# Gathers of the first table beside the products for q, and those products whole in single precision

**Profile.** One profiled execution on the slowest core, in us unless ns is written; L12 is line 12 of the kernel. 1 busy time (PEld: TensorE's weight loads), 2 busy tenths in 40 slices (PEclk: granted clock), 3 DMA queues, 4 the chain that ended last, 5 costly groups with the idle time before them and its releaser, 6 DMA issues.

```text
span 3469.1 us, 41660 instructions
## 1 busy us (share of the span) xinstructions
PE 3057.2 (88%) x16774; PEld 2350.4 (68%) x16774; DVE 2068.8 (60%) x3247; ACT 1020.1 (29%) x1924; POOL 1267.0 (37%) x1169
## 2 busy tenths in 40 slices
PE   7999999987787787777887878898888999999999
PEld 6788899986333333333333335788888988999998
DVE  1798746455677767645454454666667755566563
ACT  1001234442111111120000002444444543555553
POOL 0543232123555555545555553222222322221121
PEclk9999999998999889988898889999999999999999
DMA  4343344446999999989999996222222234444434
GB/s 163 137 155 137 140 182 183 158 146 267 408 421 421 421 421 418 418 352 423 421 421 422 421 421 267 98 98 98 98 98 98 105 114 171 159 162 165 160 146 146
DMA packets 118847, 837.89 MB, mean 242 GB/s; under 512 B 12928, under 2 KB 14976, under 8 KB 17920
## 3 DMA queue, kind: packets, MB, share of 16 engines
q0 software_dynamic: 73728, 536.90, 37.5%
q1 hardware_dynamic: 40320, 287.33, 22.2%
q10 hardware_dynamic: 4608, 10.99, 0.9%
HBM read 833.08 MB, written 2.10 MB: 241 GB/s over the span
## 4 chain that ended last, share of the span: by engine, by line
PE 61%; DMA 22%; DVE 8%; POOL 4%; ACT 3%; issue 2%; ACTq 0%; DVEq 0%; POOLq 0%
PE ps L718 61%; DMA float_at<-v_tab,float_at 21%; DVE float_at L1842 2%; POOL float_at L2551 1%; DVE float32r_at L1818 1%; DVE float_at L2299 1%; DVE float_at L2415 1%; DVE float_at L2355 1%; POOL float_at L2562 1%; POOL float32r_at L2495 1%; ACT float32r_at L1312 1%; DMA float_at<-x 0%; DVE float_at L2217 0%; DVE float_at L2282 0%; POOL float_at L2583 0%
## 5 line engine op out<-in xcount | busy, mean ns | idle before, releaser
L718 PE MATMUL ps<-float_at 128*128 128x512 f32 (+6 forms) x6612 | 1811.7, 441 | 353.4 <-DMA float_at<-v_tab,float_at 249.7
L718 PEld LDWEIGHTS ps<-float_at 128*128 128x128 f32 (+2 forms) x6612 | 1104.8, 196 | 1021.7 <-issue 625.1
L718 PE MATMUL ps<-float32r_at 128*128 128x256 f32 (+1 forms) x9952 | 1325.3, 292 | 18.9 <-POOL float32r_at L2495 8.9
L718 PEld LDWEIGHTS ps<-float32r_at 128*128 128x128 f32 x9952 | 1250.6, 193 | 51.3 <-issue 27.9
L2217 DVE CUSTOM_DVE_ANT_0 float_at<-float_at 128x2048 f32<-128x2048 f32 x256 | 583.6, 2291 | 392.5 <-DMA float_at<-u_tab,float_at 386.3
L1818 DVE TENSOR_TENSOR float32r_at<-float_at,float32r_at 128x512 fp32r<-128x512 f32 x629 | 532.7, 879 | 437.1 <-ACT float32r_at L1312 436.6
L2482 POOL TENSOR_TENSOR float32r_at<-float_at,float32r_at 128x512 fp32r<-128x512 f32 x223 | 299.2, 1344 | 1114.4 <-ACT float32r_at L1312 1114.4
L1312 ACT ACTIVATE float32r_at<-float_at 128x512 fp32r<-128x512 f32 x852 | 481.7, 620 | 252.4 <-PE ps L718 248.0
L2562 POOL DMA_INDIRECT float_at<-v_tab,float_at x256 | 377.7, 1476 | 479.8 <-PE ps L718 461.0
L2551 POOL DMA_INDIRECT float_at<-u_tab,float_at x256 | 334.7, 1308 | 113.2 <-issue 76.4
L1842 DVE SCALAR_TENSOR_TENSOR float_at<-float_at 128x256 f32<-128x256 f32 (+4 forms) x574 | 275.9, 542 | 13.2 <-POOL float_at L2583 11.6
(11 more groups left out here) (221 smaller groups left out, 1235.7 us busy)
## 6 DMA issues: line engine op xcount, KB each, us to landing
float_at<-weights SPq DMA_DIRECT2D x272, 1024.0 KB, 4.8
float_at<-u_tab,float_at POOLq DMA_INDIRECT x256, 12.7
float_at<-v_tab,float_at POOLq DMA_INDIRECT x256, 12.4
float_at<-x ACTq DMA_DIRECT2D x2, 1024.0 KB, 16.9
float_at<-bcT ACTq DMA_DIRECT2D x8, 256.0 KB, 4.3
float_at<-x ACTq DMA_DIRECT2D x1, 2048.0 KB, 11.9
float_at<-rel_rev ACTq DMA_DIRECT2D x1, 2048.0 KB, 10.7
out<-float_at SPq DMA_DIRECT2D x8, 256.0 KB, 2.5
```

What stands on the lines that cost most here:

```text
L718: return te.matmul(out_, lhsT, rhs, start=start, stop=stop, skip_group_check=True)
```

**Timings so far.**

- median of 3 runs: 3473.89 us (3469.59 to 4279.57)
- profiled execution, its own time: 3470.45 us
- its span: 3469.1 us
- mean granted TensorE clock: 0.945
- TensorE busy (matmuls): 3057.2 us, 88%
- VectorE, ScalarE, GpSimd busy: 60%, 29%, 37%
- gathers, share of the 16 DMA engines: 37.5%, 536.90 MB
- weights and the like, the same: 22.2%, 287.33 MB
- chain that ended last: TensorE 61%, DMA 22%, VectorE 8%, GpSimd 4%, ScalarE 3%

**Task.**

```python
def peer(h, w_q, sub_keys, u_tab, v_tab):
    ...
        q = (xb @ w_q).reshape(PEER_TOKEN_BLOCK, PEER_HEADS, 2, PEER_HALF)
        s = jnp.einsum('thcd,hcnd->thcn', q, sub_keys).astype(jnp.float32)
        s_top, i_top = lax.top_k(s, PEER_TOPK)
        cand = s_top[:, :, 0, :, None] + s_top[:, :, 1, None, :]
        ...
        best, pos = lax.top_k(cand, PEER_TOPK)
        expert = jnp.take_along_axis(cand_idx, pos, axis=-1)
        gates = jax.nn.softmax(best, axis=-1).astype(xb.dtype)
        u_sel = u_tab[expert]
        v_sel = v_tab[expert]
        act = jax.nn.gelu(jnp.einsum('td,thkd->thk', xb, u_sel))
        return jnp.einsum('thk,thkd->td', gates * act, v_sel)
```

**Change tried.** All sixteen blocks for q are whole, so h is no longer split before them, and the tokens are laid out by transposes of `h32`. The routing of the second head moves beside the products, as do sixteen gathers of the first table and twelve of its dots. After that the first table runs ahead of the second by 4 groups, then 3, 2 and 1 (`LEAD`).

```diff
@@ -120,7 +120,7 @@

 def whole(n):

-    return n < FIRST["conv"] or n in (FIRST["w_q"], FIRST["a_in"], FIRST["b_in"])
+    return n < FIRST["conv"] or FIRST["w_q"] <= n <= FIRST["a_in"] or n == FIRST["b_in"]


 def pool_quarters(n):
@@ -189,16 +189,35 @@
 BRANCH_DUE, BRANCH_REST = plan_branches()


+
+
+EARLY_ROWS = 12
+LEAD = [4 if n < 16 else 3 if n < 32 else 2 if n < 48 else 1 for n in range(64)]
+U_GROUPS = [[k for k in range(n + (LEAD[n - 1] if n else 4), min(64, n + 1 + LEAD[n]))] for n in range(64)]
+
+
 def plan_routing():

-    steps = [("route", 0, 0, j) for j in range(4)] + [("tokens", 0, 0, j) for j in range(8)]
-    steps += [("route", t, h, j) for t in range(2) for h in range(8) for j in range(4) if (t, h) != (0, 0)]
-    due, groups = {}, []
-    for i in range(17, 256, 18):
-        n, s = FIRST["w_q"] + i // 16, i % 16
-        if steps and not (steps[0][0] == "route" and steps[0][3] == 0 and n < FIRST["w_q"] + 2 * steps[0][2] + 2):
-            due[n, s] = steps.pop(0)
-    assert not any(s[0] == "tokens" for s in steps)
+    due = {}
+
+    def put(i, *step):
+        while (FIRST["w_q"] + i // 16, i % 16) in due:
+            i += 1
+        due[FIRST["w_q"] + i // 16, i % 16] = step
+
+    for j, i in enumerate((38, 50, 60, 76)):
+        put(i, "route", 0, 0, j)
+    for j, i in enumerate((100, 105, 113, 136)):
+        put(i, "route", 0, 1, j)
+    for j, i in enumerate((44, 54, 64, 73, 150, 170, 190, 210)):
+        put(i, "tokens", 0, 0, j)
+    for k in range(4):
+        put(88 + 2 * k, "fetch", 0, 0, k)
+    for k in range(EARLY_ROWS):
+        put(130 + 10 * k, "dot", 0, 0, k)
+        put(133 + 10 * k, "fetch", 0, 0, k + 4)
+    steps = [("route", t, h, j) for t in range(2) for h in range(8) for j in range(4) if t or h > 1]
+    groups = []
     for n in range(64):
         if n == 32:
             steps += [("tile", 0, 0, j) for j in range(13)]
@@ -468,10 +487,10 @@

     hT_hi, hT_lo = rat(64, NCH, T), rat(80, NCH, T)

-    h32 = [at(80, NCH, T), at(152, NCH, T), at(112, NCH, T)]
+    h32 = [at(80, NCH, T), at(80, NCH, T), at(112, NCH, T)]
     tile32 = at(112, 2, NCH, P)
     xT = at(96, NCH, T)
-    identr = rat(195.5, P)
+
     x_tok = at(112, 2, D)

     squares_at = [at(128, NCH, T), at(177, NCH, T), at(145, NCH, T)]
...
@@ -964,9 +981,7 @@
             if t:
                 te.wait_ge(htok_copied, j - 3)
             for i in range(4):
-                for half, v in enumerate(h_halves):
-                    last = mm(ps[:, 4 + g, i * P:(i + 1) * P], v[:, 4 * g + i, t * P:(t + 1) * P], identr,
-                              half == 0, half == 1)
+                last = te.transpose(ps[:, 4 + g, i * P:(i + 1) * P], h32[1][:, 4 * g + i, t * P:(t + 1) * P], ident)
             last.then_inc(htok_done, 1)

         def finish_tile(t, j):
@@ -993,15 +1008,14 @@
                 routing(t, h, j)
             elif kind == "tokens":
                 tokens(j)
-            else:
+            elif kind == "tile":
                 finish_tile(t, j)

         def route_tick(n, s):
             if (n, s) in ROUTE_DUE:
                 peer_step(*ROUTE_DUE[n, s])

-        linear(FIRST["w_q"], PAIR["w_q"], 16, 16, h_halves, h_ready(1), tick=route_tick, entire=h_entire(1),
-               halves_ready=h_halves_ready(1))
+        linear(FIRST["w_q"], PAIR["w_q"], 16, 16, None, h_ready(1), tick=route_tick, entire=h_entire(1))
         for n in range(NGROUP):
             t, g = group_of(n)
             for step in ROUTE_GROUP[n]:
@@ -1013,6 +1027,7 @@
                         te.wait_ge(peer_copied, 4)
                     else:
                         te.wait_ge(htok_copied, 8)
+                        te.wait_ge(acc_free_act, FREED[PAIR["w_q"] + 7])
                 te.wait_ge(v_rows[i], 16 * (n + 1))
                 te.wait_ge(diag_done, n + 1)
                 for b in range(4):
...
@@ -1340,7 +1355,7 @@
             se.wait_ge(ssq_done, r + 1)
             se.activation(squares_at[r][:, 0, :], ps[:, 3, 0:T], ACT.Sqrt, scale=1.0 / D,
                           bias=Pm("eps_rms")).then_inc(root_done, 1)
-            for g in range(4 if r else 0):
+            for g in range(4 if r == 2 else 0):
                 cs = slice(4 * g, 4 * g + 4)
                 se.wait_ge(h_scaled, 4 * r + g + 1)
                 se.activation(hT_hi[:, cs], h32[r][:, cs], ACT.Copy).then_inc(h_hi_done, 1)
...
@@ -1562,8 +1576,6 @@
             se.wait_ge(coef_done, n + 1)
             if n >= 2:
                 se.wait_ge(v_summed, 4 * (n - 1))
-            else:
-                se.wait_ge(gemm_done, DONE_AT[FIRST["a_in"] - 1])
             for i in range(GRP):
                 k = g * GRP + i
                 last = se.activation(diag[:, n % 2, i, :], ident, ACT.Copy, scale=coef[t][:, k:k + 1])
@@ -1573,16 +1585,20 @@
             se.activation(qT[:, 2 * i:2 * i + 2, :], acc, ACT.Copy).then_inc(acc_free_act, 1)

         linear(FIRST["w_q"], PAIR["w_q"], 16, 16, evac_q, route_tick)
-        coefficients(0)
+        for n in range(EARLY_ROWS // GRP):
+            coefficients(n)
         for n in range(NGROUP):
             t, g = group_of(n)
             for step in ROUTE_GROUP[n]:
                 peer_step(*step)
-            if n + 1 < NGROUP:
-                coefficients(n + 1)
             if n == 0:
                 diagonals(0)
-            if n + 1 < NGROUP:
+            ahead = n + 1 < NGROUP and (n == 0 or U_GROUPS[n] != [n + 1])
+            if ahead:
+                diagonals(n + 1)
+            for k in [3] * (n == 0) + U_GROUPS[n]:
+                coefficients(k)
+            if n + 1 < NGROUP and not ahead:
                 diagonals(n + 1)
             if g == NGROUP // 2 - 1:
                 if t == 0:
...
@@ -2202,33 +2218,44 @@
                 routing(t, h, j)
             elif kind == "tile":
                 finish_tile(t, j)
+            elif kind == "dot":
+                u_dot(j // GRP, j % GRP)

         def route_tick(n, s):
             if (n, s) in ROUTE_DUE:
                 peer_step(*ROUTE_DUE[n, s])

-        def u_dots(n):
+        def u_dot(n, i):
             t, g = group_of(n)
-            if n == 0:
-                ve.wait_ge(htok_copied, 8)
-            for i in range(GRP):
-                k = g * GRP + i
-                ve.wait_ge(u_rows[i], 16 * (n + 1))
-                ve.tensor_tensor_reduce(out=u_buf[i], in0=u_buf[i], in1=h_tok[:, t, :], scale=1.0, scalar=0.0,
-                                        op0=ALU.mult, op1=ALU.add,
-                                        accum_out=dots[t][:, k:k + 1]).then_inc(u_dotted, 1)
+            k = g * GRP + i
+            if k == 0:
+                ve.wait_ge(htok_copied, 4 * t + 4)
+            ve.wait_ge(u_rows[i], 16 * (n + 1))
+            ve.tensor_tensor_reduce(out=u_buf[i], in0=u_buf[i], in1=h_tok[:, t, :], scale=1.0, scalar=0.0,
+                                    op0=ALU.mult, op1=ALU.add,
+                                    accum_out=dots[t][:, k:k + 1]).then_inc(u_dotted, 1)
+
+        def coefficients(n):
+            t, g = group_of(n)
             ks = slice(g * GRP, (g + 1) * GRP)
             ve.wait_ge(coef_gelu, n + 1)
             ve.wait_ge(route_done, 8 * t + g // 4 + 1)
             ve.tensor_tensor(coef[t][:, ks], coef[t][:, ks], route[t][:, ks], ALU.mult).then_inc(coef_done, 1)

         linear(FIRST["w_q"], PAIR["w_q"], 16, 16, None, route_tick)
-        u_dots(0)
+        for n in range(EARLY_ROWS // GRP):
+            coefficients(n)
         for n in range(NGROUP):
-            for step in ROUTE_GROUP[n]:
-                peer_step(*step)
-            if n + 1 < NGROUP:
-                u_dots(n + 1)
+            if n:
+                for step in ROUTE_GROUP[n]:
+                    peer_step(*step)
+            for k in [3] * (n == 0) + U_GROUPS[n]:
+                for i in range(GRP):
+                    u_dot(k, i)
+                coefficients(k)
+            if n == 0:
+                for step in ROUTE_GROUP[n]:
+                    peer_step(*step)
         for j in range(9):
             finish_tile(1, j)
         for g in (0, 2):
...
@@ -2538,18 +2565,17 @@
         for step in BRANCH_REST:
             branch(*step)
         ticks(FIRST["val"], FIRST["w_q"] - FIRST["val"])
-        rms(1)
-
-
-        def u_gathers(n):
+
+
+        def u_gather(n, i):
             t, g = group_of(n)
-            ge.wait_ge(expert_done, 8 * t + g // 4 + 1)
-            for i in range(GRP):
-                k = g * GRP + i
-                if n:
-                    ge.wait_ge(u_dotted, 4 * (n - 1) + i + 1)
-                ge.indirect_dma_start(out=u_buf[i], out_offset=None, in_=u_tab, in_offset=bass.IndirectOffsetOnAxis(
-                    ap=expert[t][:, k:k + 1], axis=0)).then_inc(u_rows[i], 16)
+            k = g * GRP + i
+            if i == 0:
+                ge.wait_ge(expert_done, 8 * t + g // 4 + 1)
+            if n:
+                ge.wait_ge(u_dotted, 4 * (n - 1) + i + 1)
```

(29 more changed lines are left out.)

**Outcome.** The kernel needs nearly the same time, 0.5% more.

The changed kernel took 3490.2 us (median of 5 runs, 3485.38 to 3491.88) against 3473.32 us before: a ratio of 1.005, 95% interval 1.0038 to 1.0062. It became about 17 us slower where 27 us less were forecast. One run of the kernel before, at 4279.57 us, counts in its median but not in the ratio, which compares fast runs alone.

What follows compares the result with a forecast made beforehand. The DMA engines, full at 421 GB/s, were taken to set the pace of the table fetches. Early rows -25 us, later end of products +8, hole at the half -10: about -27 us, to 3446 us, range 3425 to 3468.

Steps and rivals of the forecast that it cites:

- the full queue: Table fetches after the products for q: DMA engines full at 421 GB/s, so one row costs 2.49 us.
- ten early rows: Beside the products for q: sixteen rows fit where about six came before, so ten gained, 25 us.
- a later end of the products: Products for q, now all whole blocks, were put to end about 8 us later.
- a hole filled at the change of half: DMA stream at the change of token half: 11.5 us lost there, of which 10 us should be filled.
- the lead: First table several groups ahead of the second: dots may fall behind without starving the second table; 10 us gained.
- the finished tile: At the change of token half: VectorE works it off before the next dots, and GpSimd's gathers wait for those.
- the seam: Where the products for q end and the gathers follow: about 8 us later, and the queue may run dry.
- A whole block: One unsplit block of the products for q, put at 6.8 us: 7.5 us less 0.7 us for woven-in work.
- The strongest way to the other side: Costlier whole blocks, a queue idle at the products' end and new holes: ends near 3490 us; slower by over 2%: 0.02.
- blocks of 7.5 us: Adverse case, products for q: whole blocks cost the full 7.5 us instead of 6.8 us.
- idle queue at the seam: Adverse case, where the products for q end: the DMA queue idles 20 us.
- new holes behind the first table: Adverse case, gathers: the second table's rows, now behind the first's, open new holes in the DMA stream; no separate size.

**Why the prediction was wrong.**

**The main cause: scores and top 16 fell into one group.** The kernel became 17 us slower because the new routing plan moved the scores of a head (the products of q with the keys, on TensorE) into the same group of gathers in which VectorE takes their top 16. TensorE makes them only after the sums of the group before, so VectorE stood still (144.6 us from 900 to 1440 us, up to 13.9 us at a time), its dots came late, GpSimd's in-order gathers waited for the dots (112.2 us), and the DMA engines fell from 421 GB/s to 399 from 900 to 1160 us, and from 419 to 407 from 1200 to 1440 us. With the scores put one group ahead again, the changed kernel took 3468.0 us instead of 3490.2. With the scores put into the same group, and nothing else changed, the kernel before took 3489.65 us instead of 3473.22, and its gathers fell to 405 GB/s from 900 to 1160 us.

The Trainium skill, in "Perfetto Trace Analysis", section "Tensor Engine Instruction (MATMUL, LD_WEIGHTS)", says that VectorE, ScalarE and GpSimd are strict FIFO. The trace agrees: VectorE's dot starts only behind the top 16 that had waited 13.32 us, and a gather of the first table that waited 6.17 us for a dot held back the second table's gathers behind it.

**The step that failed outright: the full queue was taken to stay full.** The prediction priced each row moved out of a stage where the DMA engines set the pace at 2.49 us, and took that pace for given. That pace hung on the order of four engines' work, which the diff changes in the line that lists the routing steps; 421 GB/s was a result of that order, not a property of the stage. The sum was -25 us for ten early rows, 8 us for a later end of the products and -10 us for a hole filled at the change of half. The loss by a changed order stood nowhere in it: it is 22 us, by the run with the scores ahead.

**The second step that failed: the lead was taken for a pure gain.** It should have filled 10 us of the hole at the change of half. The hole stayed, 218 GB/s from 1560 to 1580 us, and with the scores ahead 238 GB/s from 1540 to 1560 us. The prediction read it as VectorE at work on the finished tile (the first half of the tokens); VectorE stood 19.17 us there before the change and 16.63 us after it, for a result of ScalarE that waits for sums on TensorE. Its dots stand behind that, and GpSimd issues in order: the gather of the first table waited 15.04 us for a dot, since its buffer is one of four, and the second table's rows stood behind it. The lead did not change this: with it given up row by row VectorE still stood 19.76 us there. And the lead has to be given up again. It is, in three groups that gather from the second table alone, and such a group goes at the pace of TensorE's sums, as GpSimd's timeline of the changed kernel shows:

```profile
1180.16 0.94 POOL L2588 DMA_INDIRECT float_at<-v_tab,float_at  x1 [8.65 <-PE ps L737]
1183.60 0.94 POOL L2588 DMA_INDIRECT float_at<-v_tab,float_at  x1 [2.50 <-PE ps L737]
1187.03 0.94 POOL L2588 DMA_INDIRECT float_at<-v_tab,float_at  x1 [2.50 <-PE ps L737]
```

One row every 3.43 us, where the full queue takes one every 2.49 us, behind a wait of 8.65 us. With the lead given up one row in every fifth group instead, on top of the scores ahead, the kernel took 3453.7 us: 14 us less than with the scores ahead alone, or 12 us when each is held against the kernel before as measured beside it.

**What held.** The early rows were worth 17 us at 900 us (40 gathers issued instead of 33), which is the forecast's 25 us less the 8 us for a later end of the products (the seam). A whole block took 6.9 us where 6.8 us had been put. That the 8 us held is in part luck: the products ended 3.5 us later than before, not 8 us, but the queue stood nearly empty behind them, 84 GB/s from 820 to 840 us. Issuing the second table's first gathers ahead of those that wait for dots, with the scores ahead, gave 3466.5 us against 3468.0 us, a difference that the intervals do not settle.

So the balance of the change is: some 17 us won by early rows, about 22 us lost by the pairing of scores and top 16, 12 to 14 us lost where the lead is given up in whole groups. This makes 17 to 19 us slower, and 17 us were measured. The first figure is counted from the gathers issued by 900 us, not measured alone; the run with both losses taken away, 17.3 us under the kernel before, agrees with it.

The strongest way to the other side that was named came to 3490 us as well, and that is in part luck. Its blocks of 7.5 us took 6.9 us. Its idle queue at the seam came nearly as named (84 and 308 GB/s from 820 to 860 us are 21 us lost at 421 GB/s; the kernel before lost 11 us from 820 to 880 us), but that is already in the 17 us above. Its new holes behind the first table came too, but by causes that it does not name: dots late for want of scores, and groups without a row of the first table.

**What to carry to other kernels.**

A stage keeps the DMA engines full only as long as other engines free its buffers in time. Before pricing bytes that leave such a stage, look at which steps the change puts into the same slot of the loop (here, a group), and whether a producer on one engine and its consumer on another now meet in one slot. Work that is fetched ahead must be given back somewhere: count the slots in which only the other stream runs, and price them by the slowest engine of that stream; give the lead back a row at a time, so that the queue stays nearly full.

**What the runs showed of the hardware.**

With rows of 1.05 MB on 16 engines the gathers of the kernel before held 421 GB/s from 1600 to 2000 us. The Trainium skill, in "DMA: Bandwidth & Descriptors", section "Where 436 GB/s comes from", gives 435.2 GB/s as the limit of the ports on trn2; the trace stays 3% below it. What was not expected is that a window can show a DMA share of 1.00 and still move less: 407 GB/s from 1200 to 1440 us of the changed kernel, against 421 GB/s at 1.01. In this case the rate, and not the share, showed the loss.
